# Where the per-head sums of squares are made: from ScalarE to GpSimd and VectorE, in a two-layer hybrid decoder trunk

## The chip, the cores and the metric

The kernel runs on one core of a Trainium2 chip. The metric is the device time of one execution in microseconds. The kernel before takes 438.57 us, the median of 3 runs (438.38 to 438.58).

## The reference, cut to what matters

Two layers on x of 256 tokens by 1024. Each normalises its input, projects it, mixes, gates with SiLU and projects back onto the residual stream. The change lies in layer 1, an attention with 16 heads of 128; its queries and keys are normalised per head before the rotary turn:

```python
h = rms_norm(x, norm_g)
q, k, v, z = jnp.split(h @ w_in, 4, axis=-1)        # each 256 x 2048
q = rope(rms_norm(heads(q), q_norm))                # per token and head: x / sqrt(mean(x*x) + EPS) * gain
k = rope(rms_norm(heads(k), k_norm))
o = moba_attention(q, k, v)   # 256 tokens are one block: plain causal softmax attention
return x + (o * silu(z)) @ w_out
```

## The kernel before, in words

Every large product is made in float32 precision out of three passes: a weight granule (512 rows by 512 columns, 1 MB) lands in `raw`, ScalarE rounds it into `w_hi` (`weight_hi`, L355), VectorE subtracts that to get `w_lo` (`weight_lo`, L813), and TensorE multiplies high by high, high by low and low by high (`granule`, L567). Granules go round a ring of four slots, and both engines prepare them three ahead of their use. SyncE loads them, each when the slot's earlier granule has been split.

Layer 1 goes in four groups of four heads. A group has eight granules on TensorE, j = 0 to 7: two each for q, k, v and z. Between them TensorE does the attention of the group before (`attend`, L756), and after j = 6 and j = 7 it turns the roped q and k of its own group (`turn_qk`, L740). `turn_qk(g, 0)` waits for `roped[0]` and `turn_qk(g, 1)` for `roped[1]`.

What leads there for q and k of one group (i = 0 and 1): ScalarE takes the product out of PSUM into `qk[i]` (`qkv_evacuate`, L471), 128 partitions by 2 x 512. It then squares it head by head, 8 instructions that sum as they go (`accum_out`), and adds the constant 128*EPS. GpSimd (`norm_rope`, L314) raises the 8 sums to the power -1/2 (L322), for k multiplies each head by it (L329), and makes the rotary parts: four products of 128 x 256 (L336) and two of 128 x 512 (L340). VectorE adds the parts (`rope_sum`, L963). GpSimd does q of a group, then k, and nothing else in this stage.

Each engine runs one list in order, written out by hand. `layer1` of VectorE (L981) is the list that matters: for j = 0 to 7 a `w(j)` (`weight_lo` of the granule three ahead), and between them `head_max` (masked maximum of the scores, L938), `head_out` (scales and gates a head's output, L951), `rope_sum(g, 0)` after `w(4)`, `rope_sum(g, 1)` after `w(6)`, `gate_z` at the end. `layer1` of ScalarE (L514) holds `w(j)`, the exponentials, the evacuations.

Of the kernel before, what the change touches and what calls it, by code (L numbers as in the profile page):

```python
# [94 lines left out]
def bass_hybrid_trunk(nc, x, w_in0, w_pool0, w_out0, w_in1, w_out1, xT_in, gains_in, qk_gains, table, pool_table,  # L95
                      later_table, out):
    with ExitStack() as ctx:
        def sb(name, shape, dt=F32):
            return ctx.enter_context(nc.sbuf_tensor(name, shape, dt))
# [28 lines left out]
        rstd = sb("rstd", [P, TT])  # L128
        rstd_half = sb("rstd_half", [P, TT])
        minus_half = sb("minus_half", [P, 8])  # L130
        qk_mean = sb("qk_mean", [P, 2, TT, HPG])
        qk_sum = sb("qk_sum", [P, 2, TT, HPG])
        q_rstd = sb("q_rstd", [P, 2, TT, HPG])
        k_rstd = sb("k_rstd", [P, TT, HPG])
        row_max = sb("row_max", [P, HPG, TT])
# [54 lines left out]
        y_turned, y_hi, y_split = sem("y_turned"), sem("y_hi"), sem("y_split")  # L190
        x1_made = sem("x1_made")
        qkv_out = [sem("q_out"), sem("k_out"), sem("v_out")]
        summed = [sem("q_summed"), sem("k_summed")]
        squared = [sem("q_squared"), sem("k_squared")]
        qk_scaled = sem("qk_scaled")
        rope_parts = [sem("q_rope_parts"), sem("k_rope_parts")]
        roped = [sem("q_roped"), sem("k_roped")]
# [70 lines left out]
        @block.gpsimd  # L268
        def _(pool):
            chain = Chain(pool, pool_chain)  # L270
            chain.done(pool.memset(ident[:, :], 0.0))
            pool.affine_select(out=ident[:, :], in_=ident[:, :], compare_op=ALU.not_equal, fill=1.0, base=0,
                               pattern=[[-1, P]], channel_multiplier=1).then_inc(ident_made, 1)
            chain.done(pool.memset(minus_half[:, :], -0.5))
            pool.memset(ones[:, :], 1.0)
            for n in range(2):
                for k in range(GK):
                    piece = slice(k * COLS, (k + 1) * COLS)
                    pool.wait_ge((*piece_landed[n], raw_landed[n])[k], 16)
                    pool.tensor_scalar(w_hi[:, n, piece], raw[:, n, piece], 1.0, 1.0, ALU.mult,  # L280
                                       ALU.mult).then_inc(piece_hi, 1)

            def row_norm():

                chain.done(pool.tensor_scalar(mean[:, :], mean[:, :], 1.0, EPS, ALU.mult, ALU.add))
                chain.done(pool.tensor_tensor(rstd[:, :], mean[:, :], minus_half[:, 0:TT], ALU.pow))
                pool.tensor_scalar(rstd_half[:, :], rstd[:, :], 0.5, 1.0, ALU.mult, ALU.mult).then_inc(rstd_made, 1)

            pool.wait_ge(raw_landed[2], 16)
            pool.tensor_scalar(w_hi[:, 2, 0:2 * COLS], raw[:, 2, 0:2 * COLS], 1.0, 1.0, ALU.mult,  # L290
                               ALU.mult).then_inc(half_hi[0], 1)
            pool.wait_ge(mean_made, 1)
            row_norm()
            chain.done(pool.memset(mask[:, :], 0.0))
            chain.done(pool.affine_select(out=mask[:, P:], in_=mask[:, P:], compare_op=ALU.is_ge, fill=MASKED,
                                          base=0, pattern=[[-1, P]], channel_multiplier=1))
            pool.wait_ge(table_landed, 2 * 16)
            half = HEAD_DIM // 2
            chain.done(pool.tensor_scalar(gain_k, gain_k, HEAD_DIM ** 0.5, 1.0, ALU.mult, ALU.mult))
            for i, gain in enumerate((gain_q, gain_k)):  # L300
                for t in range(TT):
                    cos = staged[:, C_COS + t * HEAD_DIM:C_COS + (t + 1) * HEAD_DIM]
                    sin = staged[:, C_SIN + t * HEAD_DIM:C_SIN + (t + 1) * HEAD_DIM]
                    pool.tensor_tensor(rope_tab[:, 2 * i, t, :], cos, gain, ALU.mult)
                    pool.tensor_tensor(rope_tab[:, 2 * i + 1, t, 0:half], sin[:, 0:half], gain[:, half:], ALU.mult)
                    last = pool.tensor_tensor(rope_tab[:, 2 * i + 1, t, half:], sin[:, half:], gain[:, 0:half],
                                              ALU.mult)
            last.then_inc(tables_made, 1)
            pool.wait_ge(sumsq_made, 2 * TT)
            chain.done(pool.tensor_tensor(mean[:, :], sumsq[:, :, 0], sumsq[:, :, 1], ALU.add))  # L310
            chain.done(pool.tensor_scalar(mean[:, :], mean[:, :], 1.0 / D_MODEL, 1.0, ALU.mult, ALU.mult))
            row_norm()

            def norm_rope(g, i):  # L314

                v = qk[i]
                v4 = v.rearrange("p t (h d) -> p t h d", h=HPG)
                s4 = scratch[i].rearrange("p t (h d) -> p t h d", h=HPG)
                pool.wait_ge(squared[i], g + 1)
                if i == 0 and g >= 2:  # L320
                    pool.wait_ge(exp_made, HPG * (g - 1))
                scaled = pool.tensor_tensor(q_rstd[:, g % 2] if i == 0 else k_rstd[:, :, :], qk_mean[:, i],  # L322
                                            minus_half[:, :].rearrange("p (t h) -> p t h", t=TT), ALU.pow)
                if i == 0:
                    scaled.then_inc(qk_scaled, 1)
                else:
                    chain.done(scaled)
                    for t in range(TT):
                        ins = pool.tensor_tensor(v4[:, t], v4[:, t],  # L329
                                                 k_rstd[:, t, :].unsqueeze(2).to_broadcast([P, HPG, HEAD_DIM]),  # L330
                                                 ALU.mult)
                    chain.done(ins)
                for t in range(TT):
                    for a, b in ((0, half), (half, 0)):
                        tab = rope_tab[:, 2 * i + 1, t, a:a + half].unsqueeze(1).to_broadcast([P, HPG, half])
                        ins = pool.tensor_tensor(s4[:, t, :, a:a + half], v4[:, t, :, b:b + half], tab, ALU.mult)  # L336
                chain.done(ins)
                for t in range(TT):
                    tab = rope_tab[:, 2 * i, t, :].unsqueeze(1).to_broadcast([P, HPG, HEAD_DIM])
                    ins = pool.tensor_tensor(v4[:, t], v4[:, t], tab, ALU.mult)  # L340
                ins.then_inc(rope_parts[i], 1)

            for g in range(GROUPS):
                norm_rope(g, 0)
                norm_rope(g, 1)
# [3 lines left out]
        def _(act):  # L349
# [121 lines left out]
            def qkv_evacuate(g, which, first=False):  # L471
                if first:
                    pass
                elif which < 2:
                    act.wait_ge(qk_turned[which], 2 * g)
                else:
                    act.wait_ge(o_ready, HPG * g)
                dst = (*qk, v_s)[which]
                for t in range(TT):
                    product_ready(act, t, 14 + 4 * g + which, N_L1 + 8 * g + 2 * which + 1)  # L480
                    ins = act.activation(dst[:, t, :], acc[which % 2][t][:, :], ACT.Copy, scale=rstd[:, t:t + 1])
                    ins.then_inc(qkv_out[which], 1)
                if which < 2:
                    act.wait_ge(qkv_out[which], TT * (g + 1))
                    for t in range(TT):
                        for h in range(HPG):
                            tile = slice(h * HEAD_DIM, (h + 1) * HEAD_DIM)
                            ins = act.activation(scratch[which][:, t, tile], dst[:, t, tile], ACT.Square,
                                                 accum_out=qk_sum[:, which, t, h:h + 1])
                    ins.then_inc(summed[which], 1)  # L490
                    act.wait_ge(summed[which], g + 1)
                    act.activation(qk_mean[:, which], qk_sum[:, which], ACT.Copy,  # L492
                                   bias=HEAD_DIM * EPS).then_inc(squared[which], 1)

            def qkT_out(g, i):
                for b in range(2):
# [312 lines left out]
        def _(dve):  # L809
# [141 lines left out]
            def head_out(g, h):  # L951
# [8 lines left out]
                                                   ALU.mult, ALU.mult)  # L960
                ins.then_inc(y1_made, 1)

            def rope_sum(g, i):  # L963
                dve.wait_ge(rope_parts[i], g + 1)
                dve.tensor_tensor(qk[i], qk[i], scratch[i], ALU.add).then_inc(roped[i], 1)
# [15 lines left out]
            def layer1(g, attend):  # L981
# [5 lines left out]
                if attend:  # L987
                    head_max(g - 1, 1)
                w(1)
                if attend:  # L990
                    dve.wait_ge(gate_made, TT * (GROUPS + g))
                    head_max(g - 1, 2)
                    head_out(g - 1, 0)
# [5 lines left out]
                if attend:  # L999
                    head_out(g - 1, 2)  # L1000
                w(4)
                rope_sum(g, 0)
                if attend:
                    head_out(g - 1, 3)
# [61 lines left out]
```

## Time and profile before

| | us |
|---|---|
| median of 3 runs | 438.57 |
| the profiled execution's own time | 438.38 |
| its span | 436.6 |
| TensorE busy (matmuls) | 428.2 |
| VectorE busy | 265.8 |
| ScalarE busy | 232.2 |
| GpSimd busy | 134.0 |

The span is from the first to the last instruction of the trace; 1.8 us of the execution's own time lie around it. Times in rows are us from the start of the span. PE is TensorE (PEld its weight loads), DVE is VectorE, ACT is ScalarE, POOL is GpSimd; L322 is line 322 of the kernel before. The granted TensorE clock was full (1.00) in every slice of the page but the first (0.8).

### The profile page before, as it was taken

The numbers are of one execution on the slowest core, as the hardware profiler recorded it, in microseconds if no ns is written. First come the engines' busy times: TensorE is split into PE (matmuls) and PEld (weight loads), VectorE is DVE, ScalarE is ACT, GpSimd is POOL, SyncE is SP. The second block draws the span as 40 slices with busy tenths as digits, with TensorE's granted clock in tenths as the row PEclk, the third lists the DMA queues.
The fourth block names the chain that finished last, engine by engine and source line by source line (L and its number), as shares of the span: only waits on it lengthen the run. The fifth ranks groups of instructions, "written<-read, shape, count | busy, mean of one in ns | idle before, by whom it ended". The sixth has DMA issues, their size and how long they took to land.

```text
span 436.6 us, 5600 instructions
## 1 busy us (share of the span) xinstructions
PE 428.2 (98%) x2068; PEld 358.6 (82%) x2068; DVE 265.8 (61%) x327; ACT 232.2 (53%) x409; POOL 134.0 (31%) x104
## 2 busy tenths in 40 slices
PE   6999999999999999999999999999999999999997
PEld 5788888888888888888878888888888888888885
DVE  3968454553886455435844978448984479836432
ACT  5285453545445353478536776477655776555310
POOL 4391000000000000149921697035950459400000
PEclk8999999999999999999999999999999999999999
DMA  7979729282845666335863368434683355631002
GB/s 255 390 260 332 260 66 360 91 287 98 282 108 188 194 192 193 98 97 194 266 213 99 102 192 251 129 97 135 187 257 98 96 194 192 212 112 65 0 2 96
DMA packets 38168, 75.74 MB, mean 173 GB/s; under 512 B 1536, under 2 KB 1664, under 8 KB 38144
## 3 DMA queue, kind: packets, MB, share of 16 engines
q1 hardware_dynamic: 38000, 75.40, 53.1%
q8 instruction: 15, 0.25, 0.2%
q14 instruction: 9, 0.07, 0.1%
q10 hardware_dynamic: 144, 0.02, 0.0%
HBM read 74.37 MB, written 1.05 MB: 173 GB/s over the span
## 4 chain that ended last, share of the span: by engine, by line
PE 85%; POOL 8%; DVE 4%; ACT 2%; DMA 1%; issue 0%; SPq 0%; ACTq 0%
PE acc L591 25%; PE acc L593 25%; PE acc L592 25%; PE aux L624 3%; POOL wide L336 3%; PE aux L718 2%; POOL k_s L329 1%; DVE w_lo L834 1%; PE aux L725 1%; DVE hT_lo L844 1%; DMA raw<-in_w_in_dram 1%; PE aux L736 1%; PE aux L737 1%; PE aux L717 1%; PE aux L735 1%; PE aux L658 1%
## 5 line engine op out<-in xcount | busy, mean ns | idle before, releaser
L816 DVE TENSOR_TENSOR w_lo<-raw,w_hi 128x2048 fp32r<-128x2048 f32 x65 | 160.2, 2477 | 67.6 <-ACT w_hi L358 63.4
L591 PE MATMUL acc<-w_hi,hT_hi 128*128 128x512 f32 x368 | 146.5, 398 | 0.7 <-DVE w_lo L834 0.5
L593 PE MATMUL acc<-w_hi,hT_lo 128*128 128x512 f32 x368 | 143.6, 390 | 0.0
L592 PE MATMUL acc<-w_lo,hT_hi 128*128 128x512 f32 x368 | 143.3, 389 | 0.0
L358 ACT ACTIVATE w_hi<-raw 128x2048 fp32r<-128x2048 f32 x64 | 122.2, 1916 | 27.0 <-PE acc L593 27.0
L593 PEld LDWEIGHTS acc<-w_hi,hT_lo 128*128 128x128 f32 x368 | 69.1, 188 | 14.7
L591 PEld LDWEIGHTS acc<-w_hi,hT_hi 128*128 128x128 f32 x368 | 69.1, 188 | 14.3 <-DVE w_lo L834 0.6
L592 PEld LDWEIGHTS acc<-w_lo,hT_hi 128*128 128x128 f32 x368 | 69.2, 188 | 13.6
L591 PE MATMUL acc<-w_hi,aT_hi 128*128 128x512 f32 x160 | 63.7, 398 | 0.0
L593 PE MATMUL acc<-w_hi,aT_lo 128*128 128x512 f32 x160 | 62.4, 390 | 0.0
L592 PE MATMUL acc<-w_lo,aT_hi 128*128 128x512 f32 x160 | 62.3, 389 | 0.0
L310 POOL TENSOR_TENSOR mean<-sumsq 128x2 f32<-128x2 f32 x1 | 0.2, 193 | 142.6 <-ACT ysb L376 142.6
L593 PEld LDWEIGHTS acc<-w_hi,aT_lo 128*128 128x128 f32 x160 | 30.0, 188 | 6.4
L592 PEld LDWEIGHTS acc<-w_lo,aT_hi 128*128 128x128 f32 x160 | 30.1, 188 | 5.9
L591 PEld LDWEIGHTS acc<-w_hi,aT_hi 128*128 128x128 f32 x160 | 30.1, 188 | 5.8
L322 POOL TENSOR_TENSOR q_rstd<-qk_mean,minus_half 128x8 f32<-128x8 f32 x4 | 6.6, 1639 | 71.7 <-ACT qk_mean L492 71.7
L942 DVE TENSOR_SCALAR minus_scale<-q_rstd 128x2 f32<-128x2 f32 x16 | 4.3, 266 | 36.3 <-PE aux L718 36.3
L336 POOL TENSOR_TENSOR wide<-k_s,rope_tab 128x256 f32<-128x256 f32 x16 | 25.4, 1616 | 0.3
L460 ACT ACTIVATE probs<-aux,exp_bias,q_rstd 128x128 f32<-128x128 f32 x16 | 7.2, 450 | 32.3 <-DVE exp_bias L948 32.3
L340 POOL TENSOR_TENSOR k_s<-k_s,rope_tab 128x512 f32<-128x512 f32 x8 | 22.2, 2787 | 0.3
L336 POOL TENSOR_TENSOR wide<-wide,rope_tab 128x256 f32<-128x256 f32 x16 | 21.6, 1376 | 0.0
L367 ACT ACTIVATE aT_hi<-aux 128x512 fp32r<-128x512 f32 (+1 forms) x16 | 9.1, 597 | 20.3 <-PE aux L660 12.9
(107 smaller groups left out, 456.7 us busy)
## 6 DMA issues: line engine op xcount, KB each, us to landing
raw<-in_w_in_dram SPq DMA_DIRECT2D x46, 1024.0 KB, 5.4
raw<-in_w_out_dram SPq DMA_DIRECT2D x16, 1024.0 KB, 5.1
raw<-in_w_pool_dram SPq DMA_DIRECT2D x4, 1024.0 KB, 7.1
raw<-in_w_in_dram SPq DMA_DIRECT2D x8, 256.0 KB, 5.4
wide<-in_xT_dram SPq DMA_DIRECT2D x4, 256.0 KB, 5.3
xs<-in_x_dram SPq DMA_DIRECT2D x1, 1024.0 KB, 9.0
out_dram<-ysb SPq DMA_DIRECT2D x4, 256.0 KB, 2.0
k_s<-in_pool_table_dram SPq DMA_DIRECT2D x1, 288.0 KB, 10.9
```

What stands on the lines that cost most here:

```text
L322: scaled = pool.tensor_tensor(q_rstd[:, g % 2] if i == 0 else k_rstd[:, :, :], qk_mean[:, i], minus_half[:, :].rearrange("p (t h) -> p t h ...
L336: ins = pool.tensor_tensor(s4[:, t, :, a:a + half], v4[:, t, :, b:b + half], tab, ALU.mult)
L340: ins = pool.tensor_tensor(v4[:, t], v4[:, t], tab, ALU.mult)
L358: act.activation(w_hi[:, slot, :], raw[:, slot, :], ACT.Copy).then_inc(hi_made, 1)
L367: act.activation(dst[:, bass.ds(f0, 2), :].rearrange("p f s -> p (f s)"), aux[bank][:, :], ACT.Copy).then_inc(made, 1)
L460: act.activation(probs[:, 0:P], aux[h % 2][:, 0:P], ACT.Exp, bias=exp_bias[:, h, 0:1], scale=q_rstd[:, g % 2, 0, h:h + 1], accum_out=row_s ...
L591: pe.matmul(a, shi, whi, start=first and k == 0, stop=False)
L592: pe.matmul(a, shi, wlo, start=False, stop=False)
L593: ins = pe.matmul(a, slo, whi, start=False, stop=last and k == GK - 1)
L624: ins = pe.transpose(aux[dst_banks[f // 2]][:, c:c + P], src[:, t, f * P:(f + 1) * P], ident[:, :])
L718: pe.matmul(s[:, P:3 * P], qT[:, h, P:SEQ], kT[:, h, :], start=True, stop=True).then_inc(scores_ready, 1)
L816: dve.tensor_tensor(w_lo[:, slot, :], raw[:, slot, :], w_hi[:, slot, :].bitcast(F32), ALU.subtract).then_inc(w_split, 1)
```

## The change

The squares and sums leave ScalarE. GpSimd squares `qk[i]` into `scratch[i]` in one instruction of 128 x 1024; VectorE sums the 128 squares of each head in one `tensor_reduce` to 8 sums; GpSimd adds 128*EPS from a table `head_eps`, raises to the power -1/2 as before, and for k multiplies the 8 results by sqrt(128) from `head_root` (before, this factor was multiplied into the gain of k once at the start). The semaphores `squared` and `summed` change their roles: GpSimd now signals `squared`, VectorE waits for it and signals `summed`, GpSimd waits for that. In VectorE's list `sum_squares(g, 0)` stands after `w(1)`, and `sum_squares(g, 1)` after `w(4)` and ahead of `rope_sum(g, 0)`.

```diff
@@ GpSimd, start
+            chain.done(pool.memset(head_eps[:, :, :], HEAD_DIM * EPS))
+            chain.done(pool.memset(head_root[:, :, :], HEAD_DIM ** 0.5))
...
-            chain.done(pool.tensor_scalar(gain_k, gain_k, HEAD_DIM ** 0.5, 1.0, ALU.mult, ALU.mult))
@@ GpSimd, norm_rope(g, i)
                 v = qk[i]
+                pool.wait_ge(qkv_out[i], TT * (g + 1))
+                pool.tensor_tensor(scratch[i], v, v, ALU.mult).then_inc(squared[i], 1)
...
-                pool.wait_ge(squared[i], g + 1)
+                pool.wait_ge(summed[i], g + 1)
+                chain.done(pool.tensor_tensor(qk_mean[:, i], qk_sum[:, i], head_eps[:, :, :], ALU.add))
...
                     chain.done(scaled)
+                    chain.done(pool.tensor_tensor(k_rstd[:, :, :], k_rstd[:, :, :], head_root[:, :, :], ALU.mult))
@@ ScalarE, qkv_evacuate(g, which)
-                if which < 2:
-                    act.wait_ge(qkv_out[which], TT * (g + 1))
-                    for t in range(TT):
-                        for h in range(HPG):
-                            tile = slice(h * HEAD_DIM, (h + 1) * HEAD_DIM)
-                            ins = act.activation(scratch[which][:, t, tile], dst[:, t, tile], ACT.Square,
-                                                 accum_out=qk_sum[:, which, t, h:h + 1])
-                    ins.then_inc(summed[which], 1)
-                    act.wait_ge(summed[which], g + 1)
-                    act.activation(qk_mean[:, which], qk_sum[:, which], ACT.Copy,
-                                   bias=HEAD_DIM * EPS).then_inc(squared[which], 1)
@@ VectorE
+            def sum_squares(g, i):
+                dve.wait_ge(squared[i], g + 1)
+                dve.tensor_reduce(qk_sum[:, i], scratch[i].rearrange("p t (h d) -> p t h d", h=HPG), AX_X,
+                                  ALU.add).then_inc(summed[i], 1)
...
                 w(1)
+                sum_squares(g, 0)
...
                 w(4)
+                sum_squares(g, 1)
                 rope_sum(g, 0)
```

## Rows read from the trace of the kernel before

**Rows 1.** The page: busy time of each engine over the whole span.
```profile
PE 428.2 (98%) x2068; PEld 358.6 (82%) x2068; DVE 265.8 (61%) x327; ACT 232.2 (53%) x409; POOL 134.0 (31%) x104
```

**Rows 2.** Waits of TensorE for others: us in total, times, longest.
```profile
PE aux L624 <- DVE k_s L965: 0.7, 1, 0.7
```

**Rows 3.** The chain that ended last, group 0: start us, us, what.
```profile
187.04 1.38 ACT wide L481 x2
188.45 2.46 ACT wide L488 x16
191.23 1.65 POOL q_rstd L322
...
202.39 1.60 POOL k_rstd L322
204.06 6.04 POOL k_s L329 x2
210.18 7.81 POOL wide L336 x4
218.05 2.55 POOL k_s L340 x2
220.63 1.24 DVE k_s L965
221.91 1.09 PE aux L624 x8
```

**Rows 4.** GpSimd by line: duration ns min/median/max, first and last start.
```profile
L340 POOL TENSOR_TENSOR wide<-wide,rope_tab x8: 1285/1291/1292, 199.9 to 352.0; 128x512 f32<-128x512 f32 x8
...
L336 POOL TENSOR_TENSOR wide<-wide,rope_tab x16: 734/738/2787, 192.8 to 349.9; 128x256 f32<-128x256 f32 x16
...
L329 POOL TENSOR_TENSOR k_s<-k_s,k_rstd x8: 1040/3035/3089, 204.1 to 360.5; 128x512 f32<-128x512 f32 x8
...
L305 POOL TENSOR_TENSOR rope_tab<-wide x4: 313/325/2369, 25.2 to 34.3; 128x64 f32<-128x64 f32 x4
```

**Rows 5.** VectorE by line, the same columns.
```profile
L816 DVE TENSOR_TENSOR w_lo<-raw,w_hi x65: 2277/2292/3309, 26.7 to 414.3; 128x2048 fp32r<-128x2048 f32 x65
...
L965 DVE TENSOR_TENSOR k_s<-k_s,wide x4: 1224/1226/1226, 220.6 to 376.2; 128x1024 f32<-128x1024 f32 x4
```

**Rows 6.** Timeline, GpSimd: smallest two-input product; group 1 behind its q.
```profile
177.44 0.19 POOL L310 TENSOR_TENSOR mean<-sumsq 128x2 f32<-128x2 f32 x1 [142.57 <-ACT ysb L376]
...
251.70 1.64 POOL L322 TENSOR_TENSOR k_rstd<-qk_mean,minus_half 128x8 f32<-128x8 f32 x1 [4.48 <-ACT qk_mean L492]
...
263.52 6.54 POOL L340 TENSOR_TENSOR k_s<-k_s,rope_tab 128x512 f32<-128x512 f32 x2
```

**Rows 7.** Timeline, ScalarE: the key's second evacuation in group 0.
```profile
198.60 0.69 ACT L481 ACTIVATE k_s<-acc,rstd 128x512 f32<-128x512 f32 x1 [2.03 <-PE acc L593]
```

**Rows 8.** Timeline, VectorE: w(3), w(4), rope_sum(0), w(5) and w(6), rope_sum(1), group 1.
```profile
253.46 3.14 DVE L816 TENSOR_TENSOR w_lo<-raw,w_hi 128x2048 fp32r<-128x2048 f32 x1 [2.27 <-ACT w_hi L358]
...
258.08 2.39 DVE L816 TENSOR_TENSOR w_lo<-raw,w_hi 128x2048 fp32r<-128x2048 f32 x1
260.39 1.75 DVE L965 TENSOR_TENSOR wide<-wide 128x1024 f32<-128x1024 f32 x1
...
263.31 5.58 DVE L816 TENSOR_TENSOR w_lo<-raw,w_hi 128x2048 fp32r<-128x2048 f32 x2
270.09 1.23 DVE L965 TENSOR_TENSOR k_s<-k_s,wide 128x1024 f32<-128x1024 f32 x1 [1.19 <-POOL k_s L340]
```

**Rows 9.** Timeline, TensorE: `turn_qk(1, 1)`, never idle before it.
```profile
274.99 1.04 PE L624 MATMUL aux<-ident,k_s 128*128 128x128 f32 x8
```

**Rows 10.** Stretches: length, busy us (instructions) of PE, PEld, DVE, ACT, POOL, clock, DMA.
```profile
5.00:7.50 2.50, 0.70 (x2) 0.30 (x2) 0.69 (x1) 1.96 (x5) 1.75 (x2) 1.00 1.04 387
7.50:10.90 3.40, 3.21 (x7) 2.10 (x8) 3.33 (x5) 2.32 (x5) 2.76 (x5) 0.50 1.03 366
10.90:14.00 3.10, 3.10 (x15) 2.54 (x14) 3.10 (x5) 1.43 (x3) 2.28 (x3) 1.00 1.05 402
...
222.80:275.80 53.00, 53.00 (x271) 44.90 (x269) 37.89 (x56) 33.48 (x76) 27.13 (x16) 1.00 0.54 161
```

More of the change, by code:

```diff
@@ L130, in bass_hybrid_trunk @@
         minus_half = sb("minus_half", [P, 8])
+        head_eps = sb("head_eps", [P, TT, HPG])
+        head_root = sb("head_root", [P, TT, HPG])
+        qk_sum = sb("qk_sum", [P, 2, TT, HPG])
         qk_mean = sb("qk_mean", [P, 2, TT, HPG])
-        qk_sum = sb("qk_sum", [P, 2, TT, HPG])
         q_rstd = sb("q_rstd", [P, 2, TT, HPG])
@@ L192, in bass_hybrid_trunk @@
         qkv_out = [sem("q_out"), sem("k_out"), sem("v_out")]
+        squared = [sem("q_squared"), sem("k_squared")]
         summed = [sem("q_summed"), sem("k_summed")]
-        squared = [sem("q_squared"), sem("k_squared")]
         qk_scaled = sem("qk_scaled")
```

## The prediction

> **What bounds the kernel now.** I read the page first: TensorE is busy for 98% of the span, ScalarE for 53%, GpSimd for 31% [rows 1]. So no instruction taken from ScalarE can shorten anything unless TensorE waits for it. The waits of TensorE say whether it does: in all of layer 1 it waits once for another engine, 0.7 us for the key's rope sum of group 0 [rows 2]; in group 1 it is busy for all of its 53.0 us [rows 10]. That is all that could be won, about 1 us.
>
> Then the chain that ended last [rows 3]. In layer 1 it leaves TensorE once: evacuation of q at 187.04, ScalarE's squares, GpSimd from 191.23 to 220.60 almost without a pause, VectorE's sum, TensorE's turn at 221.91. The reader is to see that this path, q then k on one GpSimd, is already exactly as long as TensorE's own work of group 0. Whatever is added to it is paid. In group 1 it is shorter: the sum ends at 270.09 + 1.23 = 271.32, the turn starts at 274.99 [rows 8, 9], a slack of 3.67 us. Groups 2 and 3 repeat group 1, 53.04 us later each.
>
> Last the single durations. GpSimd's 128x512 product takes 1.29 us, or 1.04 us with the scale spread over a head, but up to 3.09; its 128x256 product takes 0.74, but up to 2.79; even a 128x64 product of 0.32 takes up to 2.37. Each maximum is 2.05 us above the minimum [rows 4]. VectorE's `w_lo` takes 2.28 us alone and up to 3.31 [rows 5]. Read together: one of the two waits for the whole of the other's instruction, and about 2.05 us of a `w_lo` is the time in which it holds what both need. That port decides this case, since GpSimd gets more instructions.
>
> **What goes away.** ScalarE loses 8 squares with their 8 reads and an add, 191.23 - 188.42 = 2.81 us on the path per q or k [rows 3], 22.5 us over eight. Beside group 0 it hides behind TensorE anyway, so by itself it is worth nothing. The removed scaling of the gain and the two memsets at the start are each some tenths of a us beside a GpSimd that waits there for data: nothing, either way (at most 0.3).
>
> **What comes, by its prices.** GpSimd's square of 128x1024: from 0.74 for 256 and 1.29 for 512 elements [rows 4] the step is 0.55 per 256, so 1.29 + 2 x 0.55 = 2.4 us. Ends: 2.1 (two of the 1.04 form) and 4.6 (two of 1.29, one hold of the port on top). VectorE's reduction of 128x1024 stands nowhere; nearest is the 128x1024 sum, 1.22 [rows 5], and I take 1.2. Ends: 1.0, and 2.4 should it run at half that rate. The add and the root multiply on 8 elements: 0.2 each, by 0.19 for 2 elements [rows 6]; ends 0.2 and 2.3, with one hold each.
>
> GpSimd's own work from the sum of k to its rope parts is then: add 0.2, power 1.64 [rows 6], root 0.2, 2 x 1.04, 4 x 0.74, 2 x 1.29 [rows 4], plus 0.1 for the hand-overs: 9.8 us with the port free. In the trace the same pieces without add and root take 220.60 - 202.39 = 18.2 us in group 0 and 270.06 - 251.70 = 18.4 us in group 1 [rows 3, 6], where 9.3 would do: 9 us are lost to the port, and this loss moves when the order moves.
>
> **Group 0.** The evacuation ends at 188.42 [rows 3]. Square to 190.85. VectorE's `w(1)` is ready at 190.3, waits for the port and ends at 192.95; the new wait stands behind it, its reduction ends at 194.15. Now `w(2)` comes at once and holds the port; I take it that the add loses to it: 196.3, then add 0.2, power 1.64, four products 2.96: 201.15. The first 1.29 product ends at 202.45, `w(3)` (its high half is made after the key's evacuation, at 199.3 + 1.9 = 201.2 [rows 7]) holds until 204.5, the second product ends at 205.8. `w(4)` holds until 207.85, the key's square ends at 210.25. VectorE has stood at `sum_squares(0, 1)` since 207.9, with `rope_sum(0, 0)`, `w(5)`, `w(6)` and `rope_sum(0, 1)` behind it. The sum of k: 211.45. Then 9.8 of GpSimd's own, 1.1 for `rope_sum(0, 0)`, which takes the port first, and two holds of 2.05 for `w(5)` and `w(6)`: 226.45. The sum 1.22: 227.7. TensorE turns at 227.7 in place of 221.9: **+5.8 us**. The queued `rope_sum(0, 0)` ends at 212.7 and is wanted at about 214.5; the weights are wanted two granules (12 us) later: neither costs.
>
> **Groups 1 to 3.** Here the square isn't the limit but the place in VectorE's list. The square of k is done by about 253.4, while before, the power started at 251.70. But the reduction is queued behind `w(3)`, a `head_out` that wants TensorE's j = 4, and `w(4)`, which starts at 258.08 in the trace, after 0.6 us lost to GpSimd's port by the `head_out` [rows 8]; free of that I take 257.6. So `w(4)` ends at 259.9, the sum at 261.1. Then 9.8 + 1.1 + 2 x 2.05 = 15.0: 276.1, and the rope sum: 277.3. The turn was at 274.99 [rows 9]: 2.3 us late. I take **2.2 us a group, 6.6 in all**, the 0.1 for overlapped hand-overs. The 3.67 us of slack are gone, and more.
>
> **The clock.** At the start of the trace TensorE idles from 4.5 to 6.5, works in pieces, and is granted half its clock (1.2 GHz in place of 2.4) from 7.5 to 10.9; then it is full again [rows 10]. Such a dip costs half of its 3.4 us, 1.7 us. The new gap of group 0, 0.7 + 5.8 us, is far longer than that one; I count one dip there and none behind gaps of 2.2 us: **+1.7 us**.
>
> The Trainium skill ("TensorE: Matmul & The Clock Gate", section "HAM oscillation — how this bites in real kernels") tells of a loop in which each wait for data sends the array back to the slow clock. Read so, all four gaps would end in a dip; the row shows one dip behind a gap as short as the later ones. Its time is among the rivals.
>
> **The sum.** 5.8 + 6.6 + 1.7 = 14.1 us on the execution's own 438.38: **452.5 us**. The median of the runs is 438.57, 0.19 higher, which makes no difference here.
>
> **Rivals.**
> 1. *The port's loss moves aside, and only group 0 pays.* For it: 9 us per key chain are port losses, and a VectorE that stands at a wait issues no `w_lo`. If in groups 1 to 3 one hold fewer falls into the chain, their 2.2 goes to 0.15. Against it: `w(5)` and `w(6)` stand right behind the reduction. 438.4 + 5.8 = 444.2, with a dip 445.9; with the add of group 0 winning the port and one hold fewer there (2 x 2.05 less) 441.
> 2. *Every gap brings a dip.* 438.4 + 12.4 + 4 x 1.7 = 457.6.
> 3. *A second wait appears in VectorE's list.* The square of k holds the port as `head_max` of the fourth head writes its bias; exponential, `probs_out` and `values` hang on it. If that is late by one hold, 2.05 a group, and is not absorbed by the late turn: 452.5 + 6.2 = 458.7. A reduction at 2.4 us gives 2.4 + 3.6 = 6.0 more, the same place.
> 4. *Nothing to measure.* GpSimd sits idle 4.48 us ahead of the power in groups 1 to 3 [rows 6], and the slack is 3.67. But group 0 has neither. 438.4.
> 5. *Faster.* The mechanism is that of rival 1 carried to its end: GpSimd, held back until the `w_lo` are past, runs its 9.8 us with a free port. It decides in group 0: to turn before 221.9 the sum of k must be out by 221.9 - 1.2 - 9.8 = 210.9 with both `w(5)` and `w(6)` past, yet they are queued behind that very reduction. At best the wait of about 1 us goes: 437.4.
>
> **How the numbers follow.** A change below 0.2%, 0.9 us, couldn't be told from none. Forecast (four gaps, up to one dip, 448 to 455) 45%; rival 1 (441 to 448) 22%; rivals 2 and 3 together (455 to 461) 23%; rival 4 5%; rival 5 2%; 3% for more than 461. The bounds of the unknown prices lie within: the add's hold -2.1, the reduction +6.0 or -0.8, squares +0.4 or up to +4. The range is 443 to 460. Slower 0.93, same 0.05, faster 0.02.
>
> **What would show it.** In the profile after, TensorE's waits must list the key's turn (the transposes out of `k_s`) four times, the first longest. The square should be near 2.4 us and the reduction near 1.2. GpSimd's power for the key should start near 211.6 or later in group 0 and near 9 us later than 251.7 in group 1, released by VectorE's reduction. Right behind group 0's gap the clock should be at 0.5 for one stretch. It is wrong if GpSimd's chain for k ends by 273.7 in group 1 (rival 1), if TensorE waits for a `w_lo` or for `probsT` (rival 3), or if the reduction's row is at 2 us or above.

## The result, and the profile after

The changed kernel takes 446.34 us, the median of 5 runs (445.14 to 447.24), beside 438.57 us for the kernel before (438.38 to 438.92): a ratio of 1.0178, 95% interval 1.016 to 1.0198. It is slower by 7.8 us. Numbers from traces are those of one profiled execution each; here it took 446.47 us, 8.1 more than the one of before, with a span of 444.7.

The page of the changed kernel, busy time of each engine:

```profile
PE 431.1 (97%) x2068; PEld 361.0 (81%) x2068; DVE 265.9 (60%) x335; ACT 213.0 (48%) x273; POOL 134.1 (30%) x125
```

ScalarE lost 19 us of work [rows 1]. GpSimd is as busy as before, 134.1 against 134.0, although it got 21 instructions more: "busy" counts the time in which it stands at the port, and it stands there less. So the shares of this line say nothing about the 8 us. TensorE's waits do (engine, line, waited for: us in total, times, longest):

```profile
PE aux L620 <- DVE k_s L966: 6.5, 4, 3.6
```

The key's turn waits in all four groups, 3.6 us in group 0 and just under 1 us in each later one; before, it was once and 0.7 us [rows 2]. The turns start at 225.08, 280.64, 334.87 and 389.10; before, at 221.91, 274.99, 328.03 and 381.07. From one turn to the next the before kernel takes 53.1 us and then twice 53.0, the changed one 55.6 and then twice 54.2. So the account of the span is +3.2 for group 0, +2.5 for group 1, +1.2 each for groups 2 and 3: 8.1.

The chain that ended last, in order of time, in group 0 of the changed kernel (start us, us, what; it answers to [rows 3]):

```profile
190.54 2.29 DVE w_lo L812
192.84 1.14 DVE qk_sum L961
...
194.05 2.19 POOL qk_mean L325
...
196.30 1.65 POOL q_rstd L328
197.95 2.79 POOL wide L343 x4
...
200.81 4.60 POOL wide L347 x2
205.41 3.91 POOL wide L321
...
209.35 1.23 DVE qk_sum L961
...
210.65 1.12 POOL qk_mean L325
...
211.84 3.58 POOL k_rstd L328
...
215.48 0.71 POOL k_rstd L334
...
216.26 2.05 POOL k_s L336 x2
...
218.38 2.84 POOL wide L343 x4
...
221.28 2.49 POOL k_s L347 x2
...
223.80 1.24 DVE k_s L966
...
225.08 1.97 PE aux L620 x8
```

It is read by comparing each length with the one that the instruction has alone. The add on 8 elements takes 2.19 and 1.12 instead of 0.20; the second 128x512 product 3.34 instead of 1.29 (4.60 for both); the key's square 3.91 instead of 1.90; the power 3.58 instead of 1.64. Each time VectorE holds the port, with a subtraction (`w_lo`) or, beside the add of 1.12, with `rope_sum(0, 0)`. From 216.26 on nothing disturbs GpSimd: the last eight instructions take 7.5 us in a row, where before they took 16.5 [rows 3].

The durations of the two new instructions, GpSimd's square and VectorE's reduction (ns min/median/max, first and last start), by line:

```profile
L321 POOL TENSOR_TENSOR wide<-wide x4: 1895/1895/1896, 188.8 to 348.4; 128x1024 f32<-128x1024 f32 x4
L321 POOL TENSOR_TENSOR wide<-k_s x4: 1888/1897/3937, 205.4 to 363.0; 128x1024 f32<-128x1024 f32 x4
...
L961 DVE TENSOR_REDUCE qk_sum<-wide x8: 1205/1210/1220, 192.8 to 371.8; 128x8 f32<-128x1024 f32 x8
```

Group 2 of the changed kernel stands for the later ones. Its timeline, first VectorE:

```profile
314.80 0.61 DVE L954 SCALAR_TENSOR_TENSOR ysb<-aux,o_scale,wide 128x128 f32<-128x128 f32 x2 [0.73 <-PE aux L733]
315.33 2.28 DVE L812 TENSOR_TENSOR w_lo<-raw,w_hi 128x2048 fp32r<-128x2048 f32 x1
317.53 1.21 DVE L961 TENSOR_REDUCE qk_sum<-wide 128x8 f32<-128x1024 f32 x1
318.66 1.21 DVE L966 TENSOR_TENSOR wide<-wide 128x1024 f32<-128x1024 f32 x1
...
321.81 2.28 DVE L812 TENSOR_TENSOR w_lo<-raw,w_hi 128x2048 fp32r<-128x2048 f32 x1
324.34 2.80 DVE L812 TENSOR_TENSOR w_lo<-raw,w_hi 128x2048 fp32r<-128x2048 f32 x1 [0.24 <-ACT w_hi L365]
```

and GpSimd:

```profile
318.82 1.11 POOL L325 TENSOR_TENSOR qk_mean<-qk_sum,head_eps 128x8 f32<-128x8 f32 x1 [8.15 <-DVE qk_sum L961]
320.01 1.64 POOL L328 TENSOR_TENSOR k_rstd<-qk_mean,minus_half 128x8 f32<-128x8 f32 x1
321.72 0.20 POOL L334 TENSOR_TENSOR k_rstd<-k_rstd,head_root 128x8 f32<-128x8 f32 x1
322.01 6.03 POOL L336 TENSOR_TENSOR k_s<-k_s,k_rstd 128x512 f32<-128x512 f32 x2
```

GpSimd has squared the key by 310.7 and then waits 8.15 us for a sum of 1.21 us. VectorE has it in its list behind a `head_out`, which waits 0.73 us for TensorE's product of probabilities and values, and behind `w(4)`. Then `w(5)` and `w(6)` each hold the port once, and the two products take 6.03 in place of 2.05.

Last the clock. Stretches of the changed kernel (length, busy us of PE, PEld, DVE, ACT, POOL, granted clock, DMA); they answer to [rows 10]:

```profile
221.00:224.50 3.50, 0.52 (x3) 0.09 (x1) 0.70 (x1) 0.69 (x1) 2.69 (x3) 1.00 0.31 119
224.50:227.90 3.40, 2.82 (x11) 2.63 (x12) 3.40 (x4) 1.42 (x3) 0.00 (x0) 0.50 0.00 0
227.90:231.00 3.10, 3.10 (x14) 2.54 (x14) 0.52 (x1) 1.58 (x1) 0.00 (x0) 1.00 0.79 191
```

From 224.5 on, at the end of group 0's gap, TensorE is granted half its clock (1.2 GHz) for 3.4 us and works in 2.8 of them; half of that is an estimate of the loss, 1.4 us. That is why group 1 costs 2.5 and not 1.2; "only k" below has the same group without a slow stretch, at 1.3.

### The profile page after: what moved, and what is told of

Read it like the earlier page. It is cut to its first block, busy times and chain, and to the rows that moved or that the text cites. A ratio compares the mean times of both kernels' runs of the same rounds, so it can differ in the third digit from the quotient of the medians.

```text
span 444.7 us, 5494 instructions
## 1 busy us (share of the span) xinstructions
PE 431.1 (97%) x2068; PEld 361.0 (81%) x2068; DVE 265.9 (60%) x335; ACT 213.0 (48%) x273; POOL 134.1 (30%) x125
## 4 chain that ended last, share of the span: by engine, by line
PE 72%; POOL 16%; DVE 8%; DMA 1%; issue 1%; ACT 1%; POOLq 0%; SPq 0%; DVEq 0%; ACTq 0%
PE acc L587 21%; PE acc L589 21%; PE acc L588 21%; POOL k_s L336 5%; POOL wide L343 3%; PE aux L620 3%; DVE w_lo L812 2%; POOL k_s L347 2%; POOL k_rstd L328 2%; DVE w_lo L830 2%; PE aux L714 2%; POOL qk_mean L325 1%; DVE qk_sum L961 1%; DMA raw<-in_w_in_dram 1%; DVE k_s L966 1%; POOL wide L347 1%
## 5 line engine op out<-in xcount | busy, mean ns | idle before, releaser
L812 DVE TENSOR_TENSOR w_lo<-raw,w_hi 128x2048 fp32r<-128x2048 f32 x65 | 151.7, 2344 | 48.3 <-ACT w_hi L365 44.2
L589 PEld LDWEIGHTS acc<-w_hi,hT_lo 128*128 128x128 f32 x368 | 69.2, 188 | 14.8
L938 DVE TENSOR_SCALAR minus_scale<-q_rstd 128x2 f32<-128x2 f32 x16 | 5.7, 357 | 39.5 <-PE aux L714 39.5
L321 POOL TENSOR_TENSOR wide<-wide 128x1024 f32<-128x1024 f32 x4 | 7.6, 1895 | 55.0 <-ACT wide L488 55.0
L966 DVE TENSOR_TENSOR k_s<-k_s,wide 128x1024 f32<-128x1024 f32 x4 | 4.9, 1225 | 27.0 <-POOL k_s L347 27.0
L336 POOL TENSOR_TENSOR k_s<-k_s,k_rstd 128x512 f32<-128x512 f32 x8 | 20.1, 2536 | 0.3
L325 POOL TENSOR_TENSOR qk_mean<-qk_sum,head_eps 128x8 f32<-128x8 f32 x8 | 7.2, 902 | 39.4 <-DVE qk_sum L961 39.4
```

Source lines behind the costliest of these rows:

```text
L325: chain.done(pool.tensor_tensor(qk_mean[:, i], qk_sum[:, i], head_eps[:, :, :], ALU.add))
L336: ins = pool.tensor_tensor(v4[:, t], v4[:, t], k_rstd[:, t, :].unsqueeze(2).to_broadcast([P, HPG, HEAD_DIM]), ALU.mult)
L589: ins = pe.matmul(a, slo, whi, start=False, stop=last and k == GK - 1)
L812: dve.tensor_tensor(w_lo[:, slot, :], raw[:, slot, :], w_hi[:, slot, :].bitcast(F32), ALU.subtract).then_inc(w_split, 1)
```

## The experiments

Theory L: the place of the reduction in VectorE's list and the shared port set the end of the key's chain. Rival P: GpSimd's new work costs, wherever it stands. Ratios are to the kernel before, with a 95% interval.

**The reduction moved up.** In the changed kernel:

```diff
                 w(3)
+                sum_squares(g, 1)
...
                 w(4)
-                sum_squares(g, 1)
```

> The changed kernel with sum_squares(g, 1) moved up in VectorE's list, from behind w(4) to behind w(3), ahead of the third head_out. Theory L (in groups 1 to 3 the place in VectorE's list sets the end of the key's chain: the square is done by 256.5, the reduction starts only at 263.3): the reduction comes about 3.7 us earlier there, TensorE's wait of some 1 us at the key's turn goes in groups 1 to 3, 3 x 1.2 = 3.6 us less, about 442.7 us. Group 0 stays as it is (turn near 225.1), since w(4) then falls into GpSimd's chain in place of ahead of it. Rival P (GpSimd's added work sets it, wherever the reduction stands): at most 0.5 us less, about 446.

Measured 442.99 us (runs 441.35 to 443.88), ratio 1.0094 (1.0072 to 1.0116), 3.4 us less than the changed kernel. TensorE's only wait at the key's turn is that of group 0, 3.4 us. From group 1 on the turns are 53.04 us apart, as before the change. That fits theory L and not P, since GpSimd has exactly the same instructions. Group 0 still pays.

**The square back on ScalarE.** In the changed kernel:

```diff
-                pool.wait_ge(qkv_out[i], TT * (g + 1))
-                pool.tensor_tensor(scratch[i], v, v, ALU.mult).then_inc(squared[i], 1)
...
+                if which < 2:
+                    act.wait_ge(qkv_out[which], TT * (g + 1))
+                    act.activation(scratch[which], dst, ACT.Square).then_inc(squared[which], 1)
```

> The changed kernel with the two squares of a group made by ScalarE (one 128x1024 Square each behind the evacuations) in place of GpSimd; reduction, add, power and root stay where the change put them. Theory L: the square is off GpSimd but the list of VectorE is unchanged, so groups 1 to 3 gain nothing and group 0 gains at most 1 us (the key's reduction can follow w(4) at once, but q's comes 1.2 us later behind a later w(1)): 445.3 to 446. Rival P (the 1.9 us of each square on the path are what the change costs): 3.2 to 3.8 us less in group 0 and 1.2 less in each later group, 439 to 440 us.

Measured 445.73 us, ratio 1.0158 (1.0143 to 1.0174): 0.6 us less. Eight squares of 1.9 us taken from GpSimd are worth next to nothing, since in the later groups it only waits longer for the same reduction. TensorE still waits in all four groups, 2.8 us in group 0 (3.6 before this edit) and 1.0 in each other.

**One subtraction moved behind the key's rope sum.** In the changed kernel:

```diff
-                w(6)
                 rope_sum(g, 1)
+                w(6)
                 w(7)
```

> The changed kernel with w(6) of VectorE's list moved behind rope_sum(g, 1). Theory L with the shared port: in groups 1 to 3 one hold of 2.05 us leaves the key's chain (the two 128x512 products by the per-head scale took 6.0 us and should take 4.0), so the wait of TensorE goes, 3.6 us less; in group 0 the w(6) stood in the shadow of the power and cost the chain only 0.5 us, so 0.5 less: about 442.3 us. Rival (no port: GpSimd's long products are long by themselves): no change, 446.3 us.

Measured 443.58 us, ratio 1.0117 (1.0102 to 1.0133): 2.8 less, where 4 were expected. GpSimd in group 1 of this kernel, timeline:

```profile
267.12 0.20 POOL L334 TENSOR_TENSOR k_rstd<-k_rstd,head_root 128x8 f32<-128x8 f32 x1
267.40 3.98 POOL L336 TENSOR_TENSOR k_s<-k_s,k_rstd 128x512 f32<-128x512 f32 x2
271.46 2.83 POOL L343 TENSOR_TENSOR wide<-k_s,rope_tab 128x256 f32<-128x256 f32 x4
```

One hold less, 3.98 in place of 6.03, and the waits of the later groups are gone: moving one subtraction takes 2.05 us out of two products of GpSimd that depend on nothing in it, as a shared port would. The last key's turn starts at 385.10 in place of 389.10, the 4 us expected. Of these 1.1 is lost again behind it, most of it in a new wait. TensorE's waits of this kernel:

```profile
PE aux L620 <- DVE k_s L966: 3.1, 1, 3.1
...
PE aux L713 <- DVE aT_lo L818: 0.8, 1, 0.8
```

Behind the last group's turn the scores wait 0.8 us for VectorE's low half of the gated output (`aT_lo`), which is queued behind `w(7)` and the moved `w(6)`.

**The same move in the kernel before.**

> The kernel before with the same single move, w(6) behind rope_sum(g, 1). By the port, one of the 128x256 products of k in group 0 that took 2.78 us takes 0.74, the key's turn there comes before TensorE is through with j = 7, and the wait of 0.7 to 1.1 us, the only one in layer 1, goes: 437.5 to 437.9 us, ratio about 0.998. Groups 1 to 3 have slack and don't change. If the port isn't the cause: 438.6.

Measured 437.69 us, ratio 0.998 (0.9971 to 0.9989). TensorE's only wait of layer 1 is gone. This version is 0.9 us faster than the kernel before, and the fastest of all here. It is the port again: the third 128x256 product of the key in group 0, started at 214.5, took 2.79 us in the kernel before and takes 0.73 here, and the turn comes at 221.00 in place of 221.91.

**Only q, and only k.** Each keeps the changed way for one of the two and the old one, on ScalarE, for the other; in the first, for instance:

```diff
+                if i == 0:
+                    pool.wait_ge(qkv_out[i], TT * (g + 1))
+                    pool.tensor_tensor(scratch[i], v, v, ALU.mult).then_inc(squared[i], 1)
...
+                if which == 1:
+                    act.wait_ge(qkv_out[which], TT * (g + 1))
...
                 w(4)
-                sum_squares(g, 1)
```

> The changed kernel with the key's sums made as before (ScalarE squares and adds, no root multiply); only the query's go by GpSimd and VectorE. Theory L: q's parts in group 0 come at about 203.4 instead of 202.4, the key's chain shifts by that 1.0 us and meets the w_lo's much as before; groups 1 to 3 keep their slack of 3.7 us, and a gap under 2 us brings no slow stretch of TensorE's clock: +0.5 to +1.5 us on 438.6, ratio 1.001 to 1.0035. Rival P (each square's GpSimd time is paid wherever it is): half of the change's cost, +3.9 us, 442.5.

> The mirror image: the query's sums as before on ScalarE, only the key's by GpSimd and VectorE. Theory L: the key's reduction in group 0 at about 208.4 in place of 209.3, turn at about 224.1, a gap of 2.6 us and the slow clock stretch behind it (about 1.4 us), and the full 1.2 us in each of groups 1 to 3, since the reduction stands behind w(4): +7.0 us on 438.6, 445.6. Rival P: +3.9 us, 442.5.

Only q: 438.71 us, ratio 1.0002 (0.9993 to 1.0012), nothing, even less than the 0.5 expected. Only k: 445.25 us, ratio 1.0159 (1.0136 to 1.0181), 87% of the whole. P wanted halves. In group 0 of "only q" the query's add waits for `w(2)` (2.18 us), but the rope parts behind it then find the port free, so the key's power starts 0.9 us later (203.27 in place of 202.35) and the key's turn only 0.2 later. The key's reduction ends in a wait of TensorE.

The expectation for "only k" missed one thing: a slow stretch behind group 0's gap. The gap came, 2.9 us, but the trace has full clock behind it. The pages' rows of the granted clock, span in 40 slices, first the changed kernel, then "only k":

```profile
PEclk9999999999999999999989999999999999999999
PEclk8899999999999999999999999999999999999999
```

The digit 8 in the middle (222 to 233 us) is the slow stretch of the changed kernel. Without one the turns of groups 0 and 1 are 54.3 us apart (224.30 and 278.61), with one they are 55.6 (225.08 and 280.64): the stretch costs 1.2 to 1.3 us. The other runs of "only k" are 444.54, 445.90 and 446.05 beside the profiled 444.60; that the two long ones had a slow stretch is argued from the size alone.

**Both moves.**

> The changed kernel with both moves, sum_squares(g, 1) behind w(3) and w(6) behind rope_sum(g, 1). Each alone had already taken TensorE's waits out of groups 1 to 3. Theory L: the two don't add, only group 0's 0.5 us is left to win: 442.3 to 442.8. If they were two separate costs, 443.0 - (446.3 - 443.6) = 440.3.

Measured 439.35 us, ratio 1.0021 (1.0011 to 1.003). Both forecasts (442.3 to 442.8, and 440.3) missed; the effects did more than add. GpSimd in group 0, first with the reduction moved up alone (timeline):

```profile
213.88 0.70 POOL L334 TENSOR_TENSOR k_rstd<-k_rstd,head_root 128x8 f32<-128x8 f32 x1
214.66 3.96 POOL L336 TENSOR_TENSOR k_s<-k_s,k_rstd 128x512 f32<-128x512 f32 x2
```

then with both:

```profile
213.74 0.70 POOL L334 TENSOR_TENSOR k_rstd<-k_rstd,head_root 128x8 f32<-128x8 f32 x1
214.51 2.04 POOL L336 TENSOR_TENSOR k_s<-k_s,k_rstd 128x512 f32<-128x512 f32 x2
```

With the reduction early, `w(4)` and `w(5)` fall beside the add and the power, and `w(6)` no longer hides beside the power: it costs a whole hold, 1.9 us. Moved away it gives that back; TensorE's gap shrinks from 3.4 to 1.6 us, and the slow stretch of the clock behind it is gone. 1.9 + 1.4 is 3.3 of the 3.6 us; the rest is open. With both moves all the new instructions still stand on GpSimd and VectorE, and together they cost 0.8 us in place of 7.8 (1.7 beside the kernel before with its `w(6)` moved too): the order made most of the change's price.

**Only q, with w(6) late.**

> Only the query's sums go by GpSimd and VectorE, and w(6) stands behind rope_sum(g, 1). The query's half of the change cost nothing by itself (438.71), and w(6) late took 0.9 us off the kernel before. If the two are independent: 437.8 us, ratio 0.998. If the query's half is only covered by the wait that w(6) late removes, about 438.5.

Measured 437.92 us, ratio 0.9983 (0.9974 to 0.9992). The query's half is free beside this move too.

**Single operations.** A kernel that leaves out the whole computation, copies x to the output and runs single operations, GpSimd's in fours; one execution.

> Nothing of the reference but a copy of x to the output; it measures single operations, four each. GpSimd alone: square of 128x1024 (one tile as both operands), product of two different 128x1024 tiles, power on 128x8, product on 128x8; then the power beside VectorE's 128x2048 subtractions, the small product beside them, the 1024 product beside them, and beside VectorE's 128x1024 reductions, then the square beside reductions. Theory: square 1.9 us as in the changed kernel, product 2.4 us by the step between 256 and 512 elements (if the size alone made it 1.9, both are alike). A power lets the port go after its 8 elements are read: the subtractions beside it take 2.3 to 2.5 us, not 3.9, though each power waits up to 2.05 us. The reductions stay at 1.21 us and the product beside them at its free time; if reductions shared the port, both would grow by 1 to 2.4 us.

By line (ns min/median/max), square of one tile, product of two tiles, VectorE's reduction, subtraction, then GpSimd's power and product on 8 elements:

```profile
L144 POOL TENSOR_TENSOR vc<-va x8: 1891/1892/1892, 6.4 to 94.1; 128x1024 f32<-128x1024 f32 x8
...
L147 POOL TENSOR_TENSOR vc<-va,vb x12: 2337/2348/4383, 13.9 to 86.2; 128x1024 f32<-128x1024 f32 x12
...
L185 DVE TENSOR_REDUCE red<-src x12: 1207/1209/1221, 79.1 to 92.0; 128x8 f32<-128x1024 f32 x12
...
L182 DVE TENSOR_TENSOR wc<-wa,wb x18: 2278/2283/4427, 30.5 to 76.8; 128x2048 f32<-128x2048 f32 x18
...
L150 POOL TENSOR_TENSOR res<-small,mh x8: 1635/1640/2243, 23.2 to 36.5; 128x8 f32<-128x8 f32 x8
...
L153 POOL TENSOR_TENSOR res<-small,mh x8: 201/1222/2245, 29.7 to 50.6; 128x8 f32<-128x8 f32 x8
```

The square takes 1.89, the product of two tiles 2.34. Beside the subtractions the product takes up to 4.38 and the subtraction up to 4.43: each waits for nearly the whole of the other (2.04 of 2.28 and 2.15 of 2.34). Beside the reductions neither changes. The power grows only from 1.64 to 2.24 beside the subtractions, and a timeline of that stretch shows two subtractions in 4.49 us, undisturbed:

```profile
34.28 4.45 POOL L150 TENSOR_TENSOR res<-small,mh 128x8 f32<-128x8 f32 x2
34.95 4.49 DVE L182 TENSOR_TENSOR wc<-wa,wb 128x2048 f32<-128x2048 f32 x2
```

So the power keeps VectorE out for little or none of its 1.64 us, and its 0.6 us more are a wait ahead of its own work. That it needs the port for reading its operands and computes with the port free is the reading that fits; no run takes the two apart.

**A gap alone.** The kernel before, with one or two powers on a spare tile behind the key's rope parts of group 0:

```diff
+                if (g, i) == (0, 1):
+                    chain.done(ins)
+                    for n in range(2):
+                        ins = pool.tensor_tensor(spare[:, n], filler[:, :], minus_half[:, :], ALU.pow)
                 ins.then_inc(rope_parts[i], 1)
```

> The kernel before with one power on 8 elements of a spare tile (1.6 us) added on GpSimd behind the key's rope parts of group 0 only, so that TensorE's gap there grows from 0.7 to about 2.4 us. Theory (a slow clock stretch comes only behind the long gaps): +1.7 us and no more, 440.2. Rival (any longer gap brings one): +1.7 + 1.4 = 441.6.

> The same with two powers (3.3 us), a gap of about 4.0 us, near that of the changed kernel. Theory: the delay of 3.3 us and a stretch of 3.4 us at half clock behind it, in which TensorE works 2.9 us and loses half: +3.3 + 1.4 = 4.7 us, 443.2. Rival (the clock has no part in the change's time): +3.3, 441.8.

With one, a gap of 2.4 us: 441.76 us, and the four runs are 440.16, 441.61, 441.92 and 442.06. Both outcomes occur, the theory's once and the rival's three times. The first is the profiled one, with full clock behind the gap:

```profile
224.00:226.00 2.00, 2.00 (x14) 1.73 (x12) 2.00 (x2) 1.73 (x3) 0.00 (x0) 1.00 0.00 0
226.00:228.00 2.00, 2.00 (x11) 1.65 (x10) 0.93 (x2) 1.17 (x1) 0.00 (x0) 1.00 0.49 72
```

The others cost 1.5 to 1.9 us more, at a mean granted clock of 0.991 to 0.996 over the whole run beside 0.999. There is no trace of them; that a slow stretch behind the gap is what they paid is argued from these two numbers. With two, a gap of 4.0 us: 443.09 us, +4.5. Stretches of that one:

```profile
226.00:229.40 3.40, 3.40 (x11) 2.72 (x10) 2.57 (x3) 2.92 (x3) 0.00 (x0) 0.50 0.21 31
229.40:233.00 3.60, 3.60 (x17) 2.95 (x16) 0.00 (x0) 0.00 (x0) 0.00 (x0) 1.00 0.78 262
```

So the clock is a term of its own: 3.3 us of delay cost 4.5, and GpSimd and VectorE have none of the change's work here.

## Why the prediction was right, and where it was too high

The direction, the place (the key's turn, in all four groups, the first longest) and the mechanism (the list of VectorE and the port) were as forecast, and 446.3 lies in the range of 443 to 460. The size was not as forecast: 14.1 us were added up, 8.1 came in the profiled execution. The forecast's own band was 448 to 455; the time fell below it, into the 441 to 448 given to rival 1, whose mechanism (only group 0 pays) did not come. So the range held by its width. Of the signs named, the four waits, the reduction near 1.2 us (1.21), the power near 211.6 (211.84) and 9 us later in a later group (9.6, counted from the turn before, in group 2), and the one slow stretch came; the square near 2.4 us did not. Term by term:

- **Group 0: 5.8 forecast, 3.2 measured.** The walk through the queues was followed to the instruction: the query's sum out at 193.97 (forecast 194.15), the add losing to `w(2)` until 196.24 (196.3), the second product losing to `w(3)` until 205.4 (205.8). Two prices were wrong. The square was worked out from products of two different tiles, 2.4 us; with one tile as both operands it takes 1.90. That is 0.5 of the 0.9 by which the key's sum was out sooner, at 210.58 in place of 211.45; the rest is `w(3)` and `w(4)`, each out a little sooner. And `w(6)` was counted as a full hold of 2.05: it ran beside the power, which had let the port go, and cost 0.5 (the root's 0.71 less its own 0.20). That is the larger error, 1.5 us; with `w(6)` moved away the root takes 0.21 and TensorE's wait is 3.1 in place of 3.6, the same 0.5. (About 0.3 of the 3.2 was there before the new instructions of layer 1: q's evacuation itself starts at 187.34 in place of 187.04, and why is open.) The Trainium skill ("SBUF — State Buffer", section "Specifications (TRN2)") has the shared pair of ports held for the whole instruction by whichever starts first. For the products the probe agrees nearly (2.15 of 2.34 us), and the forecast took the same of the power. For the power the measurement decides otherwise: two subtractions beside it take 4.49 us, where the shortest single one takes 2.28.
- **Groups 1 to 3: 2.2 each forecast, 1.2 measured.** The reduction behind `w(4)`, two holds behind it: 6.03 for the two products, and 14.8 us from sum to rope parts (318.74 to 333.56) where 15.0 was forecast. The failed term is the start of `w(4)`: the forecast kept its old start but for 0.5 us (257.6 for 258.08), 35.7 us behind the previous turn. It started 34.7 behind it (315.33 - 280.64), as soon as the `head_out` ahead of it had TensorE's values. More of the old start had been port losses than was taken off: before, `w(3)` had taken 3.14 us [rows 8] where it now takes 2.28.
- **The clock: 1.7 forecast, 1.3 measured** (2.5 - 1.2), one slow stretch behind group 0's gap and none behind the gaps of 1 us, as forecast. Part of that is luck. The forecast counted on a gap of 6.5 us and the gap was 3.6; one of 2.9 us in "only k" brought no slow stretch, and one of 2.4 us went both ways. The row from which the forecast took its dip, a slow stretch behind 2 us of idling at the start [rows 10], isn't there either in the changed kernel's profile, whose first slices have full clock. Its price was taken as half of 3.4 us, where TensorE was busy for 2.8 of them. The Trainium skill ("TensorE: Matmul & The Clock Gate", section "HAM oscillation — how this bites in real kernels") tells of a loop in which every wait ends in the slow clock; its waits are of 3 to 5 us. So it bears on group 0's gap of 3.6 us, where the trace agrees, and not on the three of 1 us, nor on the 2.2 us at which rival 2 counted them.
- **What was costed at nothing showed no cost:** ScalarE's 19 us, the memsets, the weights. TensorE has no wait for a weight in layer 1. Rival 3, a second wait in VectorE's list, didn't come: in group 2 the bias of `head_max` was late by 1.0 us beside the square (1.17 us for 0.16) and TensorE never waited for it.
- **Rival 1 had the right idea at a smaller dose.** A hold did drop out of the chain, but in group 0, beside the power, not in the later groups.

In sum 3.2 + 3 x 1.2 + 1.3 = 8.1. The 1.3 is the profiled execution's: the five runs lie between 445.14 and 447.24, and how many of them had a slow stretch no trace shows.

## What to carry to other kernels

An instruction taken from an idle-enough engine gives nothing; a reduction put on another engine's in-order list costs what stands ahead of it there, here, in each later group, 8 us of GpSimd's waiting for 1.2 us of work. When two engines share a port, count for a chain how many long operations of the other fall into it, and order the list so that they fall elsewhere: one `w(6)` moved was worth 0.9 us in the kernel before and 3.6 in the changed one with the reduction up, 1.4 of them by the clock. Weigh a gap of TensorE by its length and by what it may do to the clock.

## What the runs showed of the hardware that was not expected

GpSimd's product with one tile as both operands is faster than with two, 1.89 against 2.34 us for 128x1024. Its power on 8 elements takes 1.64 us but doesn't keep VectorE out; VectorE's subtractions beside it stay at 2.28. A gap of 2.4 us in TensorE's work went both ways from run to run (440.16 and 441.6 to 442.1), as far as times show it. One of 1.6 us (both moves) had no slow stretch behind it in the trace, and its ten runs lie between 439.03 and 439.95; one of 4.0 us was followed by a slow stretch in the trace, and all four runs lie within 0.3 us. In between the length alone doesn't decide: 2.8 us (the square back on ScalarE) and 3.1 us (`w(6)` moved) were followed by one in their traces, 2.9 us (only k) was not.
